# Values of an attention mixer as one plain fp32 product, with V kept in one piece

## The diff under test

V is no longer split. ACT copies it out of PSUM once into one of two stages; DVE has no part in it. SP stores it to `v_heads`, laid out head, row in the tile, tile, 64 numbers, so that a store has runs of 256 bytes and a later load reads 4096 bytes in a row per partition and writes 16 runs of 256 bytes. The output `out_v` is stored from the same stage. The cached V is loaded straight from the input. In SBUF, V of a head is 64 numbers and 64 ones per row. ACT makes one exponential a unit, as fp32 (`probs`); POOL makes no `p_lo`; `values` is one plain fp32 product a block, and it waits for ACT instead of POOL. Some waits move with this: the stage's reuse waits for its own stores, SP's wait for `out_v` comes earlier, and `zs` takes `vraw`'s place.

```diff
-        vS.append(put(f"v{i}", region, off + 2 * KCOLS * 4, [P, KB, 3 * HD], F32R))
+        vS.append(put(f"v{i}", region, off + 2 * KCOLS * 4, [P, KB, 2 * HD]))
...
         if h == 0:
-            sp.wait_ge(cv_out, 16 * 2)
-            sp.wait_ge(v_out, 16 * TILES)
+            wait_v_stores(sp)
         if h >= 2:
             sp.wait_ge(pv, (h - 1) * HU)
-        sp.dma_start(raw_view(vS[i])[:, 0:KB - 1, 0:2 * HD],
-                     v_rows[0:(KB - 1) * P, h].rearrange("(i p) c -> p i c", p=P)).then_inc(v_in[i], 16)
-        sp.dma_start(raw_view(vS[i])[0:DEC, KB - 1, 0:2 * HD], v_rows[(KB - 1) * P:KUSED, h]).then_inc(v_in[i], 16)
+        sp.dma_start(vS[i][:, 0:SEQ // P, 0:HD], v_heads[h]).then_inc(v_in[i], 16)
+        sp.dma_start(vS[i][:, SEQ // P:KB - 1, 0:HD],
+                     t["cache_v"][:, own].rearrange("(i p) c -> p i c", p=P)).then_inc(v_in[i], 16)
+        sp.dma_start(vS[i][0:DEC, KB - 1, 0:HD], v_sample[:, h]).then_inc(v_in[i], 16)
...
-                    sp.dma_start(v_rows[row0:row0 + r], vst[0:r, :, :]).then_inc(v_out, 16)
+                    to = v_sample if i == SAMPLE_T else v_heads[:, :, i, :].rearrange("h p c -> p h c")
+                    sp.dma_start(to, src[0:r, :].rearrange("p (h c) -> p h c", c=HD)).then_inc(v_out[i % 2], 16)
...
                     if (kind, i) == ("ko", 0):
-                        sp.wait_ge(v_out, 16 * TILES)
+                        wait_v_stores(sp)
+                        sp.wait_ge(vraw_out, 48)
...
-            pe.wait_ge(p_lo_done, n + 1)
+            pe.wait_ge(p_done, n + 1)
...
-                pe.matmul(out, hi, ph, start=first, stop=False)
-                pe.matmul(out[0:HD, :], lo, ph, start=False, stop=False)
-                mm = pe.matmul(out, hi, pl, start=False, stop=last)
+                mm = pe.matmul(bank(o_bank(h))[:, q0:q0 + w], vS[i][:, kb, :], probs[:, n % NP_RING, a:a + w], start=first, stop=last)
...
-                a.activation(high(vst, r), heads_of(src[0:r, 0:FOX_W]), ACT.Copy).then_inc(hi_ev, 1)
+                if i >= 2:
+                    act.wait_ge(v_out[i % 2], 16 * (i // 2))
+                if i == SAMPLE_T:
+                    act.wait_ge(vraw_out, 32)
+                take(n, vst[i % 2][0:r, :], src[0:r, 0:FOX_W])
...
-            a.activation(p_raw[:, n % NP_RING, 0:w], src, ACT.Exp)
-            a.activation(p_hi[:, n % NP_RING, 0:w], src, ACT.Exp).then_inc(p_hi_done, 1)
+            a.activation(probs[:, n % NP_RING, 0:w], bank(S_BANK[n % 2])[:, 0:w], ACT.Exp).then_inc(p_done, 1)
```

More of the change, by code:

```diff
@@ L117, in step @@
         self.wait()
[L122 removed]
+CACHE_K = {1: 0, 2: 1}
 def slab_groups(s):
@@ L265, in build @@
     ck = [put(f"cache_k{i}", "raw", i * FOX_W * 4, [P, FOX_W]) for i in range(2)]
-    cvt, cvst = put("cache_v", "raw", 2 * FOX_W * 4, [P, FOX_W]), put("cache_v_stage", "raw", 3 * FOX_W * 4, [P, FH, 2 * HD])
     cv = put("cv", "cv", 0, [P, CB, MIX])
-    vst = put("v_stage", "vst", 0, [P, FH, 2 * HD])
+    vst = [put(f"v_stage{i}", "vst", i * FOX_W * 4, [P, FOX_W]) for i in range(2)]
     xw = put("xw", "xwbt", 0, [P, 2, SSD_W])
@@ L313, in build @@
         qC.append(put(f"qC{i}", "raw", i * 4096 + 2 * MIX * 4, [P, 3 * P], F32R))
-    p_raw = put("p_raw", "wk", 0, [P, NP_RING, 512])
-    p_hi = put("p_hi", "wk", NP_RING * 2048, [P, NP_RING, 512], F32R)
-    p_lo = put("p_lo", "wk", NP_RING * 4096, [P, NP_RING, 512], F32R)
+    probs = put("probs", "wk", 0, [P, NP_RING, 512])
     RR, HR = 3, 3
@@ L398, in build @@
     sums_done, ex_done, w6_done, st_full, st_done = sem("sums_done"), sem("ex_done"), sem("w6_done"), sem("state_sums"), sem("state_done")
-    k_out, v_out, ko_out, vraw_out = sem("k_stored"), sem("v_stored"), sem("k_rows_stored"), sem("v_rows_stored")
-    ck_in, cv_in, ckv_out = [sem(f"cache_k{i}_in") for i in range(2)], [sem(f"cache_v{i}_in") for i in range(2)], sem("cache_k_stored")
-    cv_hi, cv_lo, cv_out = sem("cache_v_hi"), sem("cache_v_lo"), sem("cache_v_stored")
+    k_out, ko_out, vraw_out = sem("k_stored"), sem("k_rows_stored"), sem("v_rows_stored")
+    v_out = [sem(f"v_stage{i}_stored") for i in range(2)]
+    ck_in, ckv_out = [sem(f"cache_k{i}_in") for i in range(2)], sem("cache_k_stored")
     ends_out = sem("ends_stored")
@@ L409, in build @@
     a_mm, a_red, max_done, max_tr, max_row = sem("max_scores"), sem("max_reduced"), sem("max_done"), sem("max_transposed"), sem("max_rows")
-    s_mm, p_hi_done, p_lo_done, pv = sem("scores"), sem("p_hi_done"), sem("p_lo_done"), sem("values")
+    s_mm, p_done, pv = sem("scores"), sem("probs_done"), sem("values")
     o_copied, o_done = sem("o_copied"), sem("o_done")
@@ L488, in build @@
     assert VT == list(range(TILES))
[L491 to L498, removed]
+    HI = {g: n for n, g in enumerate(g for g in GROUPS if g[1] in ("k", "q", "ck"))}
     def rows_bank(tile):
@@ L742, in _ @@
             pool.wait_ge(sets_clear, 2 * i + 1)
-            for to, value in ((kA[i][:, KUSED:KCOLS], 0.0), (vS[i][:, :, 2 * HD:3 * HD], 1.0)):
-                cp.step(g.memset(raw_view(to), value))
+            cp.step(g.memset(raw_view(kA[i][:, KUSED:KCOLS]), 0.0))
+            cp.step(g.memset(vS[i][:, :, HD:2 * HD], 1.0))
             if i == 0:
                 queries_clear(i)
-            g.memset(raw_view(vS[i][DEC:P, KB - 1, 0:2 * HD]), 0.0).then_inc(sets_clear, 1)
+            g.memset(vS[i][DEC:P, KB - 1, 0:HD], 0.0).then_inc(sets_clear, 1)
             pool.wait_ge(sets_clear, 2 * i + 2)
[L751 to L762, removed]
-                g.tensor_tensor(rr[0:r, :], ssum[0:r, :], half[0:r, :], ALU.pow).then_inc(rr_done, 1)
+        for c in range(len(CHUNK)):
+            r = CHUNK[c][0]
+            pool.wait_ge(ss_done, c + 1)
+            g.tensor_tensor(rr[0:r, :], ssum[0:r, :], half[0:r, :], ALU.pow).then_inc(rr_done, 1)
         for m, r3, order in ((mom3, rstd3, MID_ORDER), (mom4, rstd4, ROW_ORDER)):
@@ L1242, in group @@
                 if i == 0:
[L1243 removed]
+                    act.wait_ge(h_done, TILES)
                 take(n, zs[0:rows(14 + i), i, :], src[0:rows(14 + i), 0:SSD_W])
[L1246 to L1250 removed]
         def prefix_exps(s):
@@ L1300, in _ @@
                     h_high(SAMPLE_T)
-                if (kind, i) == ("k", 2) and s in CACHE_V:
-                    cache_v(CACHE_V[s])
                 if s < OWN and pos == 9:
@@ L1523, in group_low @@
             src = bank(n % RING)
-            if kind not in ("k", "q", "ck", "v"):
+            if kind not in ("k", "q", "ck"):
                 return
@@ L1531, in group_low @@
                 ins = v.scalar_tensor_tensor(qst_lo[:, i, :], src[:, 0:w], HD ** -0.5, raw_view(qst_hi[:, i, :]), ALU.mult, ALU.subtract)
-            elif kind == "ck":
+            else:
                 ins = v.tensor_tensor(ckst_lo[:, :, :], src[:, 0:384].rearrange("p (b c) -> p b c", c=P), raw_view(ckst_hi[:, :, :]), ALU.subtract)
-            else:
-                r = rows(i)
-                ins = v.tensor_tensor(vst[0:r, :, 0:HD], heads_of(src[0:r, 0:FOX_W]), vst[0:r, :, HD:], ALU.subtract)
             ins.then_inc(evac[n % RING], 1)
-        def cache_v_low(j):
-            dve.wait_ge(cv_hi, j + 1)
-            v.tensor_tensor(cvst[:, :, 0:HD], heads_of(cvt[:, :]), cvst[:, :, HD:], ALU.subtract).then_inc(cv_lo, 1)
         def heads(ap, r):
@@ L1722, in _ @@
                     prefix_state(s - 1)
-                if (kind, i) == ("k", 2) and s in CACHE_V:
-                    cache_v_low(CACHE_V[s])
                 if s < OWN and pos == 9:
```

50 lines of the change are left out of this document (12 added, 38 removed).

## What the kernel has to compute

```
def fox_attend(q, k, v, c_q, c_k, pos_q, pos_k):
    s = jnp.einsum('bqhd,bkhd->bhqk', q, k).astype(jnp.float32) * (HEAD_DIM ** -0.5)
    s = s + jnp.swapaxes(c_q, 1, 2)[..., :, None] - jnp.swapaxes(c_k, 1, 2)[..., None, :]
    s = jnp.where(pos_k[None, :] <= pos_q[:, None], s, -jnp.inf)
    p = jax.nn.softmax(s, axis=-1)
    return jnp.einsum('bhqk,bkhd->bqhd', p.astype(v.dtype), v)
```

## Baseline

| what | value |
|---|---|
| time, median of 3 runs | 797.39 us (792.49 to 798.15) |
| profiled execution: span of its slowest core, core 1 | 800.7 us |
| profiled execution: spans of the eight cores | 784.0 to 800.7 us |
| mean granted TensorE clock of the cores | 0.918 (core 1) to 0.943 |
| PE busy, share of the span | 722.6 us, 90% |
| DVE busy | 498.0 us, 62% |
| ACT busy | 290.0 us, 36% |
| POOL busy | 103.2 us, 13% |

### Its profile

One profiled execution on the slowest core, in us unless ns is written; L12 is line 12 of the kernel. 1 busy time (PEld: TensorE's weight loads), 2 busy tenths in 40 slices (PEclk: granted clock), 3 DMA queues, 4 the chain that ended last, 5 costly groups with the idle time before them and its releaser, 6 DMA issues.

```text
span 800.7 us, 12804 instructions; the slowest of 8 cores (784.0 to 800.7 us)
## 1 busy us (share of the span) xinstructions
PE 722.6 (90%) x5230; PEld 699.9 (87%) x5230; DVE 498.0 (62%) x919; ACT 290.0 (36%) x475; POOL 103.2 (13%) x105
## 2 busy tenths in 40 slices
PE   1889999999999999999777898979699999999992
PEld 1889999999999999989677787859599999999992
DVE  5678566666767752675765876685655555554335
ACT  2244141514333333243443444533533333332210
POOL 0000000000000000101543444460000000000003
PEclk9989999999999999999697898869788898889997
DMA  8841222222313014257976764833236444544401
GB/s 230 225 147 60 82 94 89 67 87 76 126 43 130 20 60 122 82 151 177 200 45 138 162 136 110 234 142 115 97 129 239 159 159 163 183 180 159 158 1 54
DMA packets 59289, 100.70 MB, mean 126 GB/s; under 512 B 9616, under 2 KB 46680, under 8 KB 53344
## 3 DMA queue, kind: packets, MB, share of 16 engines
q1 hardware_dynamic: 57280, 92.82, 40.1%
q10 hardware_dynamic: 1952, 7.08, 2.8%
HBM read 80.74 MB, written 17.18 MB: 122 GB/s over the span
## 4 chain that ended last, share of the span: by engine, by line
PE 77%; DVE 8%; SPq 4%; DMA 4%; issue 3%; ACT 3%; POOL 1%; DVEq 0%; POOLq 0%; ACTq 0%
PE psum L793 21%; PE psum L795 20%; PE psum L794 20%; DMA kB<-c_lo_rows 2%; PE psum L874 2%; PE psum L788 2%; SPq L518 1%; POOL p_lo L757 1%; PE psum L939 1%; SPq L586 1%; PE psum L940 1%; PE psum L961 1%; PE psum L963 1%; PE psum L838 1%; PE psum L857 1%
## 5 line engine op out<-in xcount | busy, mean ns | idle before, releaser
L1868 DVE TENSOR_TENSOR s_lo<-s_raw,s_hi 128x2048 fp32r<-128x2048 f32 x37 | 86.7, 2343 | 85.4 <-ACT s_hi L1406 85.2
L1406 ACT ACTIVATE s_hi<-s_raw 128x2048 fp32r<-128x2048 f32 x35 | 67.0, 1915 | 123.4 <-PE psum L795 123.4
L793 PE MATMUL psum<-h_hi,s_hi 128*128 128x264 f32 x352 | 105.4, 299 | 2.3 <-DVE h_lo L1947 2.3
L794 PE MATMUL psum<-h_lo,s_hi 128*128 128x264 f32 x352 | 105.4, 299 | 0.0
L795 PE MATMUL psum<-h_hi,s_lo 128*128 128x264 f32 x352 | 105.2, 299 | 0.0
L793 PE MATMUL psum<-hT_hi,wx_hi 128*128 128x256 f32 (+1 forms) x320 | 94.4, 295 | 5.3 <-DVE hT_lo L1517 2.7
L795 PE MATMUL psum<-hT_hi,wx_lo 128*128 128x256 f32 (+1 forms) x320 | 92.6, 289 | 0.0
L794 PE MATMUL psum<-hT_lo,wx_hi 128*128 128x256 f32 (+1 forms) x320 | 92.6, 289 | 0.0
L757 POOL TENSOR_TENSOR p_lo<-p_raw,p_hi 128x512 fp32r<-128x512 f32 (+2 forms) x54 | 72.5, 1350 | 64.9 <-ACT p_hi L1348 64.7
L793 PEld LDWEIGHTS psum<-h_hi,s_hi 128*128 128x128 f32 x352 | 73.4, 208 | 2.3 <-issue 2.3
L793 PE MATMUL psum<-hT_hi,wk_hi 128*128 128x256 f32 (+2 forms) x248 | 74.1, 299 | 0.9 <-DVE wk_lo L1512 0.9
(11 more groups left out here) (276 smaller groups left out, 1775.7 us busy)
## 6 DMA issues: line engine op xcount, KB each, us to landing
s_raw<-in_w_stream SPq DMA_DIRECT2D x37, 1024.0 KB, 5.8
v<-v_rows SPq DMA_DIRECT2D x6, 1152.0 KB, 11.7
xb<-in_x_win ACTq DMA_DIRECT2D x13, 512.0 KB, 3.9
v_rows<-v_stage SPq DMA_DIRECT2D x16, 384.0 KB, 2.3
w_raw<-in_w_ch SPq DMA_DIRECT2D x10, 512.0 KB, 4.1
kB<-k_hi_ch SPq DMA_DIRECT2D x6, 592.0 KB
kA<-k_hi_ch SPq DMA_DIRECT2D x6, 592.0 KB, 6.6
kA<-k_lo_ch SPq DMA_DIRECT2D x6, 592.0 KB, 8.8
```

Of the source, the lines that this page charges most:

```text
L793: pe.matmul(out, lhs[0], rhs[0], start=first, stop=False)
L794: pe.matmul(out, lhs[0], rhs[1], start=False, stop=False)
L1406: a.activation(s_hi[u % HR][:, :, :], s_raw[u % RR][:, :, :], ACT.Copy).then_inc(s_hi_done, 1)
L1868: v.tensor_tensor(s_lo[u % HR][:, :, :], s_raw[u % RR][:, :, :], raw_view(s_hi[u % HR][:, :, :]), ALU.subtract).then_inc(s_lo_done, 1)
```

## A guess before measuring

PE was taken to bound projection and FFN, while attention (386 to 540 us) lost time to gaps and half clock. 8 − 4.9 − 8 − 9 = −14 gave 787 us profiled, 783 on the median; range 770 to 796.

## Timing with the edit

Change in run time: -2.7%.

The changed kernel takes **775.41 us** (median of 4 runs, 771.93 to 778.36) against 797.77 for the kernel before: a ratio of 0.9728, with a 95% interval of 0.970 to 0.9756, or −22 us (−19 to −24). The kernel is faster, as forecast, and inside the range of 770 to 796, but the gain is half as large again as the forecast's 14. The profiled execution has a span of 770.0 us on its slowest core, core 2, and 762.3 to 770.0 over the eight.

What follows compares the result with a forecast made beforehand.

Steps and rivals of the forecast that it cites:

- Term 1: Attention values on PE: plain fp32 products take longer than six fast ones, 0.86 against 0.71 us a unit; +8 us (+5 to +12).
- Term 2: Values of the last head: PE's wait for POOL's p_lo goes, as the unit waits for ACT alone; −4.9 us.
- Term 3: Attention's scan steps: with POOL idle, DVE's lines take their minimum and PE's waits for mx and yo go; −8 us.
- Term 4: Attention's clock: with the gaps, half-clock stretches near 455.9, 483.2 and partly 527.6 us go; −9 us (0 to −12).
- (a): PE's waits for DMA in attention: V's half-size pieces cost the same each, keys come as late as before; 0 (−4 to +4).
- (b): Projection: DVE loses one subtraction a tile, ACT keeps one copy, both beside PE; costed at nothing, −1.8 us at best.
- (c): V's store in short runs and ACT's new wait ahead of the sample tile: costed at nothing, about 3 us without cover.
- (d): SP's wait at the first of the last key groups, for stores issued a tile earlier: 0, without cover one landing.
- The clock did not stay low: Rival for attention: gaps shrink but half-clock stretches stay, shifted; −3 us, 794; chance 0.16.
- settle at 0.91: Rival for attention: without gaps the clock settles at the FFN's level, 0.91; +10.8 us, 794; chance 0.08.
- The estimate of 808 us: Attention if the peak-current limit held the clock at 13/16 over the whole stage: +25 us; no chance of its own given.
- Small pieces: Rival for V's loads: 256-byte pieces take longer than 512-byte ones and hold up the keys; +28 us, 811; chance 0.06.

Runs made afterwards that it cites:

- the run with the split put back: Changed kernel with ACT's two exponentials, POOL's subtraction into p_lo and the values' wait for POOL restored; plain product and unsplit V stay: 787.32 us, ratio 0.989.
- The fourth product: Kernel before the change with a fourth fast product a block, p_lo times lo of V: 793.01 us, ratio 0.998.
- the two runs with POOL busy: Changed kernel with POOL subtracting constants once a unit: not waited for, 783.15 us, ratio 0.984; waited for by the values, 784.5 us, ratio 0.988.
- the run with the values twice: Changed kernel with each product of the values issued twice: 806 us, ratio 1.013.

## Afterwards

### Why the prediction was right, and which of its steps were not

**Sign and range held; the sum's division did not.** Terms 2 to 4 were to give −22 and term 1 to cost 8. Measured by the run with the split put back, what POOL and the second exponential cost is 13 us, and the plain product with the unsplit V, the step forecast to cost, gave 9. The one half was forecast 9 us too good and the other 17 too bad; that the sum still lay in the range is in part luck.

**Term 1: the work right, its price wrong.** A unit takes 0.86 us in the chain, as worked out from the earlier trace rows, and the work rose by 5.5 us, inside +5 to +12. The step that failed is taking this as time on the path. With 28 us of gaps and six half-clock stretches, PE was not the bound of this stage, though the prediction read the gaps off itself; more work between the same waits lay in the gaps, and the clock fell less. The fourth product shows it without any other part of the change: +12 us of work, −2 us of time. It does not show what made the whole −9, in which V's part is not separated. That less half clock goes with more PE work is shown; what of PE's doing the clock answers to is not.

**Term 2, −4.9: gone as forecast.** No wait for POOL is left. Its own price is not separated beyond the two runs with POOL busy: 6.8 us of attention in the account, no difference in the timed runs.

**Term 3, −8: right in mechanism; its price in time is not measured by itself.** L1758 takes 0.40 to 0.41 us, and PE's waits for `mx`, `yo` and `ya` fell from 9.2 us (5.0, 3.2 and 1.0) to 0.9. The Trainium skill ("SBUF — State Buffer", Who interferes with whom) says that a DVE instruction with two SBUF inputs contends with a GpSimd instruction that reads SBUF, as its second input comes through the shared read interface. The trace agrees: the longest scaling of the kernel before, 2.32 us against 0.40, lay beside two `p_lo` in a row, of 1.27 and 1.25 us, and ended 0.2 us behind the second. A milder load gave milder stretching: 1.86 us beside two subtractions of 1.03.

**Term 4, −9: too small.** The account's clock cost fell by 13 us, beyond the bound of 12, since also the stretch near 500 went, which the prediction had put down to DMA (in its trace core 1 alone has it), and the last one as a whole. But by the run with the split put back (11.4 us), 8 of the 13 came with the plain products and the unsplit V and 5 with what POOL and the second exponential had cost. The six stretches of the earlier trace rows are 61.4 us together, not the prediction's 68; no term uses that sum.

**Costed at nothing.** (a) failed: the waits for DMA rose by 6 us on the slowest core, outside ±4 (in the mean of the cores by 7.5 and 3.6 against the two traces of before). The larger part, from 3.6 to 8.1 us, is the wait for the landing of the small stores, which (a) does not name. The keys of head 2 landed as late as before, 16.14 us behind their issue, and PE came to both earlier. (b) The first scores came at 382.5 us in the ten kernels with unsplit V and at 384.4 in the four traces with split V, −1.9 (both by the table's means): about the bound of −1.8 from the earlier trace rows and not the 0 that was chosen. (c) and (d) held: no wait of PE for V's evacuation appears in the projection.

**The rivals.** The clock did not stay low, nor did it settle at 0.91: with 82.97 of 85.70 us busy it was 1.00, and 1.00 in the FFN. By the Trainium skill's peak-current limit ("TensorE: Matmul & The Clock Gate", Part 1) three dense cores of a die suffice for 13/16. The estimate of 808 us by it did not come, and cores ran at that level, 0.81, in 5 of the 14 traces only, in the FFN or shortly ahead of it. Small pieces: V's 512 KB landed in a median of 9.6 us where 1152 KB took 11.7, and larger pieces changed no more than 5 us.

### What to carry to other kernels

In a stage with gaps, price added work of an engine by an experiment or as a range from nothing to its full length; count most of it only where few gaps are left to take it: of the 43 us of the run with the values twice 32 were paid. When waits are removed, ask which landing comes next: here the waits behind four tiny stores hid 8 of 30 us until they were removed as well. Tiny stores are to be looked for ahead of a load that PE waits for, and where an engine waits for their landing; compacting them gave −13 us, and with it the kernel stands at 0.956 of the kernel before.

### What the runs showed of the hardware

**Tiny stores slow the loads behind them, and land late themselves.** Stores of 12 and 60 bytes a run stood ahead of the keys in SP's queue, and for ten us the queue was busy for 64.8% of the time at 19 GB/s, where the same stretch with rows of 84 and 120 bytes moved 176. ACT, which waits for such a store itself, stood idle for 10.27 us.

**What the half clock costs falls when PE has more work between the same waits.** Adding 12 us of work took 6.4 us off the clock's cost; taking 19 us away added 4.

**A DVE instruction can be held up over two of POOL's.** With two SBUF inputs, a scaling of 0.40 us took 2.32 beside two subtractions of 1.27 and 1.25 us in a row.
